# Later statistics of x, GLA results turned by token tile, the last retention head's stores behind the addition, and one modulation pair in another place

**Profile.** How to read it: one execution, slowest core, us unless ns; L and a number is a source line. 1 busy time by engine, 2 the same in 40 slices (tenths; PEclk the granted TensorE clock), 3 DMA queues, 4 the chain that set the end, 5 groups by cost and what they waited for, 6 DMA issues and landing times.

```text
span 2732.3 us, 36512 instructions
## 1 busy us (share of the span) xinstructions
PE 2674.1 (98%) x13257; PEld 2059.0 (75%) x13257; DVE 1277.0 (47%) x1849; ACT 880.1 (32%) x1241; POOL 522.9 (19%) x622
## 2 busy tenths in 40 slices
PE   6999999999999999999999999999999999999998
PEld 3677777777788888888877777786868777786866
DVE  2334343334444545455555464544554463544656
ACT  1423222222222332232323534422434334422431
POOL 3201030002311103111123121231122120231113
PEclk8999999999999999999999999999999999999999
DMA  9867676667654446455554364545556364655454
GB/s 374 316 247 260 227 252 226 228 215 235 217 178 143 157 158 211 129 173 179 169 161 126 101 231 144 199 150 185 163 182 195 117 230 140 203 159 185 157 190 154
DMA packets 280707, 523.78 MB, mean 192 GB/s; under 512 B 26593, under 2 KB 125041, under 8 KB 280041
## 3 DMA queue, kind: packets, MB, share of 16 engines
q1 hardware_dynamic: 240498, 389.17, 43.1%
q0 software_dynamic: 40064, 132.69, 14.2%
HBM read 460.78 MB, written 60.96 MB: 191 GB/s over the span
## 4 chain that ended last, share of the span: by engine, by line
PE 90%; issue 3%; DMA 2%; DVE 2%; POOL 1%; ACT 1%; SPq 0%; DVEq 0%; POOLq 0%; ACTq 0%
PE acc L1713 76%; PE turn L1713 6%; PE scores L1713 3%; PE mixed L1713 3%; DMA work<-in_w_mod 1%; DMA state<-in_w_mod 1%; POOL work L571 1%; DVE state L1665 1%; PE turn L1880 0%; DMA raw<-in_w_in_e 0%; POOL small L534 0%; POOL out L656 0%; PE mixed L1880 0%; PE turn L2120 0%; PE turn L2033 0%
## 5 line engine op out<-in xcount | busy, mean ns | idle before, releaser
L1713 PE MATMUL acc<-whi,hT_hi 128*128 128x512 f32 x2496 | 988.2, 396 | 5.8 <-POOL hT_lo L709 1.8
L1713 PE MATMUL acc<-whi,hT_lo 128*128 128x512 f32 x2496 | 973.6, 390 | 0.0
L1713 PE MATMUL acc<-wlo,hT_hi 128*128 128x512 f32 x2496 | 973.3, 390 | 0.0
L1122 DVE TENSOR_TENSOR wlo<-raw,whi 128x1024 fp32r<-128x1024 f32 x413 | 524.1, 1277 | 602.7 <-ACT whi L769 602.2
L769 ACT ACTIVATE whi<-raw 128x1024 fp32r<-128x1024 f32 x413 | 435.8, 1059 | 922.2 <-PE acc L1713 908.4
L1713 PEld LDWEIGHTS acc<-whi,hT_hi 128*128 128x128 f32 x2496 | 469.2, 188 | 153.0 <-issue 51.0
L1713 PEld LDWEIGHTS acc<-whi,hT_lo 128*128 128x128 f32 x2496 | 469.0, 188 | 100.3
L1713 PEld LDWEIGHTS acc<-wlo,hT_hi 128*128 128x128 f32 x2496 | 469.5, 188 | 93.2
L1133 DVE TENSOR_TENSOR wlo<-raw,whi 128x1024 fp32r<-128x1024 f32 x131 | 166.7, 1277 | 318.5 <-ACT whi L783 317.6
L1713 PE MATMUL acc<-whi,yT_hi 128*128 128x512 f32 x768 | 301.7, 393 | 7.1 <-DVE work L1381 3.7
L1713 PE MATMUL acc<-wlo,yT_hi 128*128 128x512 f32 x768 | 299.8, 390 | 0.0
(11 more groups left out here) (241 smaller groups left out, 1784.6 us busy)
## 6 DMA issues: line engine op xcount, KB each, us to landing
raw<-in_w_in_o SPq DMA_DIRECT2D x384, 256.0 KB, 3.1
state<-in_w_mod SPq DMA_DIRECT2D x154, 512.0 KB, 5.9
raw<-in_w_in_e SPq DMA_DIRECT2D x256, 256.0 KB, 3.0
raw<-in_w_in_e SPq DMA_DIRECT2D x96, 512.0 KB, 7.1
out<-state POOLq DMA_DIRECT2D x96, 512.0 KB, 3.8
state<-in_state_gla POOLq DMA_DIRECT2D x64, 512.0 KB, 5.8
raw<-in_w_out_o SPq DMA_DIRECT2D x128, 256.0 KB, 3.5
raw<-in_w_out_e SPq DMA_DIRECT2D x32, 512.0 KB, 7.2
```

Of the source, the lines that this page charges most:

```text
L1122: dve.tensor_tensor(wlo[jj][:, :, :], raw[jj][:, :, :], whi[jj][:, :, :].bitcast(F32), ALU.subtract).then_inc(s["lo_ready"], 1)
L1713: return pe.matmul(out, lhsT, rhs, start=start, stop=stop, skip_group_check=True)
```

**Old kernel.**

| | before |
|---|---|
| median of three runs | 2,734.3 us |
| profiled execution | 2,733.85 us |
| its span | 2,732.3 us |
| TensorE busy | 2,674.1 us (98%) |
| VectorE busy | 1,277.0 us (47%) |
| ScalarE busy | 880.1 us (32%) |
| GpSimd busy | 522.9 us (19%) |
| mean granted TensorE clock | 0.992 of full |

**Computes.**

```python
h = rms_norm(x, norm_g) * (1 + scale) + shift            # shift, scale, gate = silu(c) @ w_mod + b_mod
# layer 0: 4 gMLP heads and 8 retention heads
u, va, za, q, k, vb, zb = split(h @ w_in_e)
va = head_layer_norm(gelu(va));  ya = (gelu(u) * (w_s @ va + b_s)) * silu(za)
o, S = retention(S0, rotary(q), rotary(k) * DK**-0.5, vb)  # DK = DV = 256, states are outputs
yb = rms_norm(o, ret_g) * silu(zb)
x = x + gate * (concat(ya, yb) @ w_out_e)
# layer 1: 8 GLA heads, DK = 256, DV = 512
q, k, v, z, lr = split(h @ w_in_o);  gk = log_sigmoid(lr @ w_gk2 + b_gk) / 16
o, S = gla(S0, q * DK**-0.5, k, v, gk)                     # states are outputs
y = rms_norm(o, gla_g) * silu(z)
x = x + gate * (y @ w_out_o)
# at the end: rms_norm(x, final_g)
```

**Patch.** A third modulation pair runs in the last panel of the last gMLP head, and none in the last gMLP output panel. In GLA heads the previous head's result is turned token tile by token tile, all twelve transposes behind the fourth granule, each tile in a bank of its own, where it was turned in two halves behind the third and fourth granule; the wait for the low halves moves behind the sixth granule. In output panels other than the edge one, the statistics of the panel before stand behind three splits instead of one. The last two stores of the last retention head stand behind the first x addition of the output, and the wait for all stores stands at the start of the first GLA head. In the first GLA head one split stands ahead of VectorE's decay products. The indices of yT's semaphores (Y_GL) follow, as a turn now counts three and not four.

```diff
@@ placement of the modulation pairs
-IN_HEAD = [[0, 4, 8], [4, 4, 4], [4, 4, 4], [4, 4, 4]]
+IN_HEAD = [[0, 2, 4], [2, 2, 2], [2, 2, 2], [2, 2, 3]]
...
-            for g in ((), (3, 7), (1, 3, 5, 7))[IN_HEAD[h][p] // 4]:
+            for g in {0: (), 2: (3, 7), 3: (3, 5, 7), 4: (1, 3, 5, 7)}[IN_HEAD[h][p]]:
                 nb = NBATCH * N_FIRST + 2 * len(PLACE)
                 PLACE["head", h, p, g] = (nb, nb + 1)
                 BEHIND[ph * (N_GM // 2) + 24 * (h % 2) + 8 * p + g + 2] += [nb, nb + 1]
-    for pn in range(4):
+    for pn in range(4 - ph):
         nb = NBATCH * N_FIRST + 2 * len(PLACE)
         PLACE["out", ph, pn] = (nb, nb + 1)
-        BEHIND[min(ph * (N_GM // 2) + 48 + 4 * pn + 5, N_GM - 1)] += [nb, nb + 1]
+        BEHIND[ph * (N_GM // 2) + 48 + 4 * pn + 5] += [nb, nb + 1]
@@ GpSimd, output panel: at its end
                     pool.tensor_tensor(xs, xs, out_tmp[kind][:, t, :], ALU.add).then_inc(s["x_added"], 1)
+                if kind == "rt" and before and not behind:
+                    for c in range(2, CH_RT):
+                        st_store(ret_piece, ret_s[0], B_HEADS - 1, c, (B_HEADS - 1) * CH_RT + c, 4)
@@ GpSimd, retention head: at its end
+                if isinstance(h, int) and h == B_HEADS - 1:
+                    return
                 for c in range(2, CH_RT):
                     st_store(ret_piece, ret_s[0], h, c, h * CH_RT + c, 4)
                 st_free(h + 1)
@@ GpSimd, GLA head: at its start
+                if first:
+                    st_free(B_HEADS)
                 for c in range(NST):
                     st_load(gla_piece, st_g, h, c, 2)
@@ ScalarE, new, and its use in the GLA head (VectorE's is alike, with the low half)
+            def turned_tiles(before):
+
+                kind, h, yi, yb = before
+                for t in range(NT):
+                    act.wait_ge(s["yb_full"], yi + (t + 1))
+                    act.activation(yT[0][:, yb:yb + 4, P * t:P * t + P],
+                                   turn_tile(t)[:, :].rearrange("p (q n) -> p q n", q=4),
+                                   ACT.Copy, scale=0.5).then_inc(s["yb_hi"], 1)
...
                     split(r, 2)
-                    if before:
-                        turned(before, 0)
                     split(r, 3)
-                    if before:
-                        turned(before, 2)
+                    turned_tiles(before)
                     splits(r + 1)
@@ VectorE, output panel
                 split(r, 0)
-                if not behind and kind != "gm" and not (isinstance(pn, int) and pn == 0):
-
-                    dve.drain()
-                    dve.wait_ge(s["x_added"], oi * NT + LEAD)
-                    apart(dve)
-                    x_stats(pn - 1)
+
+                def stats_before():
+                    if not behind and kind != "gm" and not (isinstance(pn, int) and pn == 0):
+                        dve.drain()
+                        dve.wait_ge(s["x_added"], oi * NT + LEAD)
+                        apart(dve)
+                        x_stats(pn - 1)
...
                 if edge:
+                    stats_before()
...
                     split(r, 2)
+                    stats_before()
                     split(r, 3)
@@ VectorE, GLA head
                     split(r, 2)
-                    if before:
-                        turned(before, 0)
                     split(r, 3)
-                    if before:
-                        turned(before, 2)
+                    turned_tiles(before)
...
                 split(r + 2, 1)
+                if first:
+                    split(r + 2, 2)
...
-                split(r + 2, 2)
+                if not first:
+                    split(r + 2, 2)
                 split(r + 2, 3)
@@ TensorE, new, and the first projection of the GLA head
+            def turn_tiles(before):
+
+                kind, h, yi, yb = before
+                pe.wait_ge(s["up_done"], h * (2 * CH_GL) + (2 * N_RT + 2 * CH_GL))
+                for t in range(NT):
+                    pe.wait_ge(s["y_done"], h * NT + (Z_GL + t + 1 + LEAD))
+                    for q in range(4):
+                        ins = pe.transpose(turn_tile(t)[:, P * q:P * q + P], onc[:, t, P * q:P * q + P], ident[:, :])
+                    ins.then_inc(s["yb_full"], 1)
...
-            def end_steps(before, at):
-
-                if not before:
-                    return {}
-                return {at: lambda: turn_out(before, 0), at + 1: lambda: turn_out(before, 2),
-                        at + 2: lambda: turned(before)}
+            def tiles_turned(before):
+
+                pe.wait_ge(s["yb_lo"], before[2] + NT)
...
-                        for nb in PLACE["out", ph, pn]:
+                        for nb in PLACE.get(("out", ph, pn), ()):
                             group_batch(nb)
...
-                    project(r, ai, {1: gates, **end_steps(before, 2)})
+                    project(r, ai, {1: gates, 3: lambda: turn_tiles(before), 5: lambda: tiles_turned(before)})
```

More of the change, by code:

```diff
@@ L281, in qk_bank, with turn_tile @@
             return (T[0], T[1], SC)[t]
+        def turn_tile(t):
+            return (T[0], T[1], SC)[t]
         def turn_bank(kind, q, wide):
@@ L320, in gla_pair @@
                 e["gla"](ph * 2 + 1, r + (10 if mid else 6), ai + (7 if mid else 3), ph * 4 + O_GL,
-                         ("gl", ph * 2, ph * 8 + Y_GL, 0), None, False)
+                         ("gl", ph * 2, ph * 6 + Y_GL, 0), None, False)
             def out_panel(kind, ph, pn, before, edge=False):
@@ L325, in out_panel @@
                     "rt": (ph * 8 + 16, ph * 20 + (R_RT + 16), ph * 12 + (A_RT + 8), ph * 8 + (Y_RT + YB), ph * 4 + O_RT),
-                    "gl": (ph * 8, ph * 16 + (R_GL + 12), ph * 10 + (A_GL + 6), ph * 8 + (Y_GL + YB), ph * 4 + O_GL),
+                    "gl": (ph * 8, ph * 16 + (R_GL + 12), ph * 10 + (A_GL + 6), ph * 6 + (Y_GL + 7), ph * 4 + O_GL),
                 }[kind]
@@ L348, in mid_panels @@
                     e["out"]("gl", pn, ph * 8 - 8, pn + (ph * 16 + (R_GL - 2)), pn + (ph * 10 + (A_GL - 3)),
-                             ph * 8 + Y_GL, pn + (ph * 4 + (O_GL - 4)), False, None, True)
+                             ph * 6 + Y_GL, pn + (ph * 4 + (O_GL - 4)), False, None, True)
             gla_pair(0, None, None)
             with eng.Fori(1, 3) as ph:
-                gla_pair(ph, ("gl", ph * 2 - 1, ph * 8 + (Y_GL - 4), 4), lambda: mid_panels(ph))
-            gla_pair(3, ("gl", 5, 2 * 8 + (Y_GL + 4), 4), lambda: mid_panels(3))
-            out_panels("gl", 3, ("gl", 7, 3 * 8 + (Y_GL + 4), 4))
+                gla_pair(ph, ("gl", ph * 2 - 1, ph * 6 + (Y_GL - 3), 4), lambda: mid_panels(ph))
+            gla_pair(3, ("gl", 5, Y_GL + 15, 4), lambda: mid_panels(3))
+            out_panels("gl", 3, ("gl", 7, Y_GL + 21, 4))
             e["finish"]()
@@ L1286, in turned, with turned_tiles @@
                                              op0=ALU.mult, op1=ALU.subtract).then_inc(s["yb_lo"], 1)
+            def turned_tiles(before):
+                kind, h, yi, yb = before
+                for t in range(NT):
+                    dve.wait_ge(s["yb_hi"], yi + (t + 1))
+                    hi = yT[0][:, yb:yb + 4, P * t:P * t + P]
+                    dve.scalar_tensor_tensor(out=yT[1][:, yb:yb + 4, P * t:P * t + P],
+                                             in0=turn_tile(t)[:, :].rearrange("p (q n) -> p q n", q=4), scalar=0.5,
+                                             in1=hi.bitcast(F32),
+                                             op0=ALU.mult, op1=ALU.subtract).then_inc(s["yb_lo"], 1)
             def silu(z0, th, z, t0=0, t1=NT):
```

**Effect.** Run time went down by 0.53%.

The changed kernel takes 2,720.91 us (median of five runs, 2,718.67 to 2,722.89); the kernel before took 2,734.57 us on the same chip (2,734.03 to 2,735.49). The ratio is 0.9947, with a 95% interval of 0.9936 to 0.9959: about 14.5 us less. From the first median of 2,734.3 us the ratio gives 2,719.8 us, just under the forecast range; the median itself lies just inside it.

A forecast was written before the change was run, and what follows sets the result against it. The tensor engine, busy 2,674.1 of 2,732.3 us, was taken to bound the kernel. Waits of 5.0 + 3.7 + 1.4 + 1.3 = 11.4 us off 2,734.3 us gave 2,722.9 us, range 2,720.5 to 2,727.5 us.

The forecast's parts named there:

- four waits of TensorE: GLA heads 5.0 us, retention output 3.7, last gMLP panel 1.4, first GLA head's third split 1.3: 11.4 us to win.
- TensorE bounds the kernel: Whole kernel: the tensor engine is busy 2,674.1 of 2,732.3 us, so only its waits can be won.
- no work was added: Whole kernel: the change adds no matrix work, as the third modulation pair is the one leaving the last gMLP panel.
- the step that priced them by their idle time alone: The four touched waits: their idle times were summed as the gain, 5.0 + 3.7 + 1.4 + 1.3 = 11.4 us.
- the clock of TensorE as full everywhere after the start: Whole kernel: the tensor engine was said to run at full granted clock after the start.
- The retention output, forecast 3.7 us: Retention output: the next panel's wait of 3.70 us goes with stores behind the addition and statistics behind three splits.
- one road: Retention output: GpSimd's addition waits 5.42 us for state stores, VectorE's statistics start behind it, the next panel waits 3.70 us.
- The GLA heads, forecast 5.0 us: Six GLA heads: waits of 0.9 us at most before the first six transposes, for GpSimd's products, go; 5.0 us.
- The fewer breaks: GLA heads: two transpose breaks per head become one, perhaps some tenths of a us more in all.
- the place, one granule later: GLA heads: with transposes one granule later, about 4 us, GpSimd's products of 5.97 us are over before them.
- The first GLA head and the first retention head, forecast 1.3 and 1.4 us: Earlier third split removes 1.3 us on a low weight half; moving the modulation pair removes 1.44 us behind last gMLP panel.
- The feared new wait: GLA heads: later conversion pushes scan, exponentials and last splits past their granules; seven heads wait some 3 us each; slower 0.03.

**Why the direction was right and the gain was larger than forecast.**

The forecast was 11.4 us less, the sum of four waits of TensorE; the ratio says 14.5 us less, and the trace shows 14.9 us won on TensorE's path. The right part: TensorE bounds the kernel, no work was added, and all four waits went. The main cause of the outcome is that they went, 6.2 us in the later GLA heads, 5.6 us in the retention output, 1.7 us in the first GLA head and 1.5 us at the first retention head; what failed is the step that priced them by their idle time alone and took the clock of TensorE as full everywhere after the start.

**The retention output, forecast 3.7 us, measured 5.6 us: the term that was mis-sized most.** The forecast took from the trace only the wait of 3.70 us. Behind it the first products still started at nearly the full rate; then eight came 0.43 us apart instead of 0.23 us, over 3.4 us, at a granted clock of 0.55 in the stretch below, nearly all of it at 1.2 GHz and the rest at 2.4 GHz. The trace of the kernel before, from 1427.5 to 1431.0 us (busy time and instructions of TensorE, its weight loads, VectorE, ScalarE and GpSimd, then the granted clock, the share of the DMA engines and GB/s):

```profile
1427.50:1431.00 3.50, 3.50 (x10) 2.73 (x10) 1.45 (x2) 0.00 (x0) 3.50 (x3) 0.55 0.85 259
```

Ten products in 3.5 us, where the changed kernel starts 17 in the same window at a clock of 1.00. Eight products 0.43 us apart instead of 0.23 us cost 8 x 0.20 = 1.6 us, and 3.7 + 0.2 + 1.6 = 5.5 us, where 0.2 us is the overlap told below. That the clock fell because TensorE stood idle, and not because of the busy DMA queues and GpSimd beside it, was shown on a kernel with the old order of stores and statistics by filling the wait with 20 unused products: the panel started at the same distance, but at a clock of 1.00 with products 0.23 us apart. Another 20 products behind the third panel, where nothing waited, cost 3.5 us, and 3.5 - 1.6 = 1.9 us agrees with the 1.96 us by which the filled kernel's stretch was longer than the unfilled one's (57.05 against 55.09 us). The Trainium skill, page TensorE: Matmul & The Clock Gate, section What's actually happening, says of this clock that "the default state is throttled, and activity releases the throttle"; by that rule, the trace agrees, a stop can be paid twice.

Not every stop is, and the length of the last wait alone does not tell which. In seven of the eight traces the waits of 1.3 and 1.8 us near by were followed by products at the full rate. In the kernel with the filled wait the same wait of 1.82 us at the start of layer 1's first projection was followed by a stretch at half clock, with products 0.43 us apart (its timeline, and the busy times of 3.3 us behind it):

```profile
1465.06 0.50 PE L1734 MATMUL acc<-whi,hT_hi 128*128 128x512 f32 x1 [1.82 <-POOL hT_lo L713]
...
1466.88 0.63 PE L1734 MATMUL acc<-whi,hT_hi 128*128 128x512 f32 x1
1467.31 0.63 PE L1734 MATMUL acc<-wlo,hT_hi 128*128 128x512 f32 x1
```

```profile
1466.20:1469.50 3.30, 3.30 (x10) 2.56 (x9) 2.80 (x6) 0.59 (x2) 2.21 (x3) 0.50 0.53 156
```

Why it fell there and in no other kernel stays open. It cost nothing in the end: from the norm to the first GLA head's turns that kernel took 60.15 us, the kernel before 60.14 us.

**How the late addition held TensorE: one road of two.** The forecast followed one road: stores landing, addition, VectorE's statistics, splits, eviction, next panel. For the kernel before that reading is right, as VectorE goes from the addition to the eviction without idle time:

```profile
1420.53 1.88 DVE L1150 BATCH_NORM_STATS2 stats<-x  x3 [10.44 <-POOL x L617]
1422.32 3.48 DVE L1122 TENSOR_TENSOR wlo<-raw,whi 128x1024 fp32r<-128x1024 f32 x3
1425.71 1.88 DVE L1381 TENSOR_TENSOR work<-acc,work 128x512 f32<-128x512 f32 x3
```

There is a second road right behind it: GpSimd asks for the panel's gate rows only behind the addition, and the eviction needs them. In the kernel before they were asked for last at 1420.64 us and landed 4.4 us later, at 1425.0 us, 0.7 us before the eviction. With the stores put back alone and the statistics left late the kernel took 2,727.49 us, and TensorE waited 4.05 us, the eviction having stood 2.10 us for the gate rows. With the statistics put back alone it took 2,719.80 us and the stretch from the second retention output panel to layer 1's norm 49.66 us against 49.67 us. So moving the stores carries the 5.6 us, and moving the statistics won nothing: without the late stores the gate rows hold the eviction anyway (that stretch 56.61 us with late statistics, 55.09 us with early ones), and with them the addition is over in time.

**The GLA heads, forecast 5.0 us, measured 6.2 us.** The six waits of 0.8 to 0.9 us cost 0.93 to 1.14 us each, by the distance between the same operations. Products start 0.23 us apart but are shown 0.39 us long, so an idle row counts only from the end of the last one and misses 0.16 us of the stop: in one head the starts of the last product and the first transpose were 1.19 us apart, 0.96 us more than the usual 0.23, and the row said 0.80 us. By this distance the six stops are 6.0 us in all; the remaining 0.2 us were not traced. The fewer breaks, which the forecast named as a possible extra, are not it: the head that never waited gained under 0.1 us. The forecast gave the gain to the place, one granule later, and in the changed kernel GpSimd's products do end 3 us before the transposes there. But the place was not needed: with the transposes in the old place and each tile asking only for its own product the kernel took 2,720.56 us, and the six heads were only 0.1 to 0.3 us longer than in the changed one. The tile form alone wins most of the gain; what the place alone would win was not run.

**The first GLA head and the first retention head, forecast 1.3 and 1.4 us, measured 1.7 and 1.5 us.** Both steps agree with the traces. With the split of the low weight half ahead of the decay products, the wait of 1.3 us for it is gone; with only the retention output's parts of the change in place it was there, and the head took 23.48 us against 21.82 us. Part of the surplus of the first is the same 0.16 us. For the second, the modulation pair in the last gMLP panel stood in the load queue ahead of the first retention weights; in the kernel before one wait of that queue for TensorE lasted 15.4 us, ScalarE stood 14.69 us for the weights, and VectorE made three late splits ahead of its eviction. In the changed kernel ScalarE's wait for weights there and TensorE's wait behind it are gone; with only the retention output's parts of the change in place a wait of 1.3 us stood there, and the stretch was 1.31 us longer than in the changed kernel. The two moves were not tried singly; the division into 1.7 and 1.5 us between them rests on their places, 800 us apart.

**The feared new wait did not come.** The later conversion of the turned result was thought to put the next split about 1 us later and, at worst, to cost some 3 us in each of seven heads; no wait for the scan or the splits appeared there.

**What to carry to other kernels.**

A wait of the bounding engine is priced by the distance between the operations on either side of it, less their usual distance, and by the rate of the products behind it; the idle row alone is a lower bound, and behind the stop of 3.70 us here the slow products added 1.6 us to it. When GpSimd's queue is late, list everything that it issues next: here the loads of the gate rows were ready only 0.7 us ahead of VectorE's statistics and splits, so moving the statistics alone could win that much at most, and measured no gain. And a consumer that asks for one tile at a time in its old place won 5.2 of the 6.2 us here.

**What had not been expected of the hardware.**

- Behind idle times of 3.65, 3.70 and 4.05 us the products ran 0.43 us apart for 3.2 to 5.3 us; the longest wait was followed by the longest slow stretch. Behind 1.3 and 1.8 us they ran at the full rate, but for one wait of 1.82 us in the kernel with the filled wait, which 3.3 us at a granted clock of 0.50 followed.
- The same gate rows, 256 KB asked for by GpSimd, landed 4.4 us after the issue in the kernel before and 9.6 us after it in the changed one, where the DMA engines are busier just then (their share from issue to landing was 0.45, and is 0.88). That the load on the engines is the cause was not tried. The eviction stood 0.66 us for these rows, until 1422.19 us, without holding up TensorE.
- The start of the kernel, the same code in all, varied by 3 us between profiled executions, twice the smallest of the four gains.
